# Two heads' K and V instead of three on arrival, the mixer in heads 6 and 7, and an earlier first block of w_out

### Which function is being tuned?

```python
proj = _rmsnorm(h, g_mix) @ w_in                      # D = 2048 -> 4096
u, q, k, v = split(proj)                              # 1024 columns each, 8 heads of 128
# mixer A: trailing means over 2, 4, 8, 16 tokens on four groups of 256 channels, minus the token
a = einsum('blgc,gcd->blgd', mean_g(u) - u, w_pool) * pool_scale
# mixer B: two softmax maps per head, block-causal mask, T5 bias
w = softmax(q1 k1' * s + bias) - lam * softmax(q2 k2' * s + bias)
b = rmsnorm(w @ v, g_subln) * (1 - lambda_init)
h = h + concat([a, b]) @ w_out
h = h + (silu(n @ w_gate) * (n @ w_up)) @ w_down      # n = rmsnorm(h, g_ffn), D_FF = 5632
y = rmsnorm(h, g_final)
# also returned: k, v of the new tokens and the last 15 rows of the pooling group
```

### Which lines change?

Heads 0 and 1 get their K and V on arrival (products of 256 columns); head 2's K and V become filler of head 0, and so on, so that head 7's are filler of head 5. The mixer blocks are filler of heads 6 and 7, four each, the groups in the order 3, 2, 1, 0. `ktm` and the w_out and feed-forward buffers are placed anew, and `wo[0]` is loaded once head 7's last cache keys are turned. Four tiles of block 0 are opened over 15 of the 16 blocks of 128 weight rows before head 7's output is turned, and closed after it. In the start, x's first tile is issued ahead of the parameters and `gbc` behind x's second; the bias table is spread for heads 0 and 1 late in arrival and for heads 2 to 7 after the caches of head 0, and the first three weight slices are issued later.

```diff
-NKV = 3
+NKV = 2
+
+MIX = {6: (6, 7, 4, 5), 7: (2, 3, 0, 1)}
+BLOCKS = MIX[6] + MIX[7]
+TURN = {j: i for i, j in enumerate(BLOCKS)}
+LAST = BLOCKS[-1]
...
-        own += [(("pad",), 9000), (("pad",), 9000)] + [(("uo", 3, dc, t), 500) for dc in range(2) for t in range(3)]
+        own += [(("pad",), 6000)] + [(("uo", 0, dc, t), 500) for dc in range(2) for t in range(3)]
...
-    wk3 = sb("wk3", [128, 16, 384], BF16)
-    wv3 = sb("wv3", [128, 16, 384], BF16)
+    wk2 = sb("wk2", [128, 16, 256], BF16)
+    wv2 = sb("wv2", [128, 16, 256], BF16)
...
-                    mm = pe.matmul(bkf(b)[0:R, 0:384], lhsT=src[:, c, :], rhs=w[:, c, :], start=(c == 0), stop=(c == 15))
+                    mm = pe.matmul(bkf(b)[0:R, 0:256], lhsT=src[:, c, :], rhs=w[:, c, :], start=(c == 0), stop=(c == 15))
...
+
+        pe.wait_ge(d_wo[0], 16)
+        for tt in range(4):
+            b, v = take(("o", 0, tt), tt)
+            wait_all(v)
...
+            for c in range(15):
+                pe.matmul(bkf(b), lhsT=abT[:, c, tt * 128:(tt + 1) * 128], rhs=wo[0][:, c, :], start=(c == 0), stop=False)
         o_turned(7, 0)
         o_turned(7, 1)
...
+        for tt in range(4):
+            pe.matmul(bkf(tt), lhsT=abT[:, 15, tt * 128:(tt + 1) * 128], rhs=wo[0][:, 15, :], start=False, stop=True).then_inc(full[tt], 1)
...
         for i, (cb, tt) in enumerate(OUT):
+            if i < 4:
+                continue
...
-        w_issue(0)
-        for i in range(2):
-            pool.wait_ge(*gone[("r8", i)])
-        pool.dma_start(out=r8d.ap(), in_=r8[:]).then_inc(d_r8d, 16)
-        pool.wait_ge(d_r8d, 16)
-        pool.dma_start(out=rscr.ap(), in_=bass.AP(r8d, 0, [[LTOT, 8], [0, 128], [1, LTOT]])).then_inc(d_rscr, 16)
-
-        pool.wait_ge(*gone["ohc"])
-        w_issue(1)
-        w_issue(2)
...
+            if x == 5:
+                for t in range(2):
+                    pool.wait_ge(*gone[("r8", t)])
+                pool.dma_start(out=r8d.ap(), in_=r8[:]).then_inc(d_r8d, 16)
+                w_issue(0)
+            if x == 6:
+                pool.wait_ge(d_r8d, 16)
+                pool.dma_start(out=rscr.ap()[0:2], in_=bass.AP(r8d, 0, [[LTOT, 2], [0, 128], [1, LTOT]])).then_inc(d_rscr, 16)
+            if x == 8:
+
+                pool.wait_ge(*gone["ohc"])
+                w_issue(1)
+                w_issue(2)
...
+        pool.dma_start(out=rscr.ap()[2:8], in_=bass.AP(r8d, 2 * LTOT, [[LTOT, 6], [0, 128], [1, LTOT]])).then_inc(d_rscr2, 16)
         pool.dma_start(out=wp[:], in_=w_pool.ap().rearrange("g (cc p) d -> p g cc d", p=128)).then_inc(d_wp, 16)
...
-                    if kind == "um" and lab[1] == 7:
-
-                        b, nf = use[lab[:3]]
-                        pool.wait_ge(full[b], nf)
-                        for x in range(3):
-                            pool.wait_ge(d_kst[x], kst_sent[x])
-                        wo_issue(0)
...
+                elif kind == "ct" and lab[2:] == (1, 2):
+
+                    b, nf = use[lab]
+                    pool.wait_ge(full[b], nf)
+                    for x in range(3):
+                        pool.wait_ge(d_kst[x], kst_sent[x])
+                    wo_issue(0)
...
+        sp.dma_start(out=xs[0][:], in_=xin.ap()[R_SAMP:R_SAMP + 128, :]).then_inc(d_xs[0], 16)
...
-        for n in range(NXS):
-            x_load(n)
+
+        x_load(1)
+        sp.dma_start(out=gbc[:], in_=gmix.ap().partition_broadcast(128)).then_inc(d_g, 16)
+        x_load(2)
...
-        b, nf = use[("um", 7, 2)]
+        b, nf = use[("um", LAST, 2)]
         sp.wait_ge(full[b], nf)
         sp.dma_start(out=hres[:, 0:4, :], in_=bass.AP(xin, 128 * D, [[D, 128], [256 * D, 4], [1, D]])).then_inc(d_h[0], 16)
```

More of the change, by code:

```diff
@@ L158, in _mixer @@
         out += main(j) + late
-        late = (result(j // 2 - 1) if j % 2 == 0 and j else []) + sums(j)
+        late = (result(j // 2 + 1) if j % 2 == 0 and j < 6 else []) + sums(j)
     return out, late
@@ L169, in _beside @@
         return rest + _keys_values(h + NKV)
-    blocks = {5: (0, 1, 2), 6: (3, 4, 5), 7: (6, 7)}
-    late = _mixer(blocks[h - 1])[1] if h > 5 else []
-    main, own = _mixer(blocks[h])
+    late = _mixer(MIX[6])[1] if h == 7 else []
+    main, own = _mixer(MIX[h])
     if h == 7:
-        own += [(("pad",), 9000), (("pad",), 9000)] + [(("uo", 3, dc, t), 500) for dc in range(2) for t in range(3)]
+        own += [(("pad",), 6000)] + [(("uo", 0, dc, t), 500) for dc in range(2) for t in range(3)]
         return main[:5] + late + main[5:] + own
@@ L219 @@
     SLICES += [("q", _h + 1)] if _h < 7 else []
-    SLICES += [("k", _h + NKV), ("v", _h + NKV)] if _h < 8 - NKV else [("u", _j) for _j in {5: (0, 1, 2), 6: (3, 4, 5), 7: (6, 7)}[_h]]
+    SLICES += [("k", _h + NKV), ("v", _h + NKV)] if _h < 8 - NKV else [("u", _j) for _j in MIX[_h]]
 SLICE_AT = {x: i for i, x in enumerate(SLICES)}
@@ L296, in build_program @@
     Kb = sb("Kb", [128, 10, 128], BF16)
-    Kb3 = [Kb[:, 3 * i:3 * i + 3, :] for i in range(3)]
+    Kb3 = [Kb[:, 2 * i:2 * i + 2, :] for i in range(3)]
+    ktm = [sb(f"ktm{i}", [128, 17, 128], BF16) for i in range(2)]
     QT = [sb(f"QT{i}", [128, NQ], BF16) for i in range(2)]
@@ L329, in build_program @@
     PT = [sb(f"pt{i}", [128, 1024], BF16) for i in range(4)]
-    ktm = [sb(f"ktm{i}", [128, 17, 128], BF16) for i in range(2)]
     kcT = [sb(f"kcT{i}", [128, 2064], BF16) for i in range(2)]
@@ L359, in build_program @@
     hres = sb("hres", [128, 9, D], F32, 39 * K)
-    wo = [sb(f"wo{i}", [128, 16, 512], BF16, 111 * K + i * 16 * K) for i in range(4)]
-    wgu = [sb(f"wgu{i}", [128, 16, 2, 256], BF16, 175 * K + i * 16 * K) for i in range(2)]
+    wo = [sb(f"wo{i}", [128, 16, 512], BF16, 123 * K + i * 16 * K) for i in range(4)]
+    WG = (196352, 111 * K)
+    wgu = [sb(f"wgu{i}", [128, 16, 2, 256], BF16, WG[i]) for i in range(2)]
     n2T = abT
[L365 to L373, removed]
+    gbcF = sb("gbcF", [128, D], F32, 111 * K)
+    xbF = sb("xbF", [128, D], BF16, 119 * K)
+    junkF = sb("junkF", [128, D], BF16, 187 * K)
+    actT = [sb(f"actT{i}", [128, 4, NQ], BF16, 127 * K + i * 9216) for i in range(2)]
+    sgt = [sb(f"sgt{i}", [128, 512], F32, 145 * K + i * 2048) for i in range(2)]
+    wd = [sb(f"wd{i}", [128, 4, D], BF16, 149 * K + i * 16 * K) for i in range(2)]
+    gbcH = sb("gbcH", [128, D], F32, 181 * K)
+    junkH = sb("junkH", [128, 1024], BF16, 189 * K)
     score = nc.alloc_psum_tensor("score", [128, 2048], F32)
@@ L393, in build_program @@
     s_seq, s_oh, s_r8, s_st0 = sem("dve_step"), sem("onehot_cols"), sem("r8_ready"), sem("state_zero")
-    d_par, d_oh, d_r8d, d_rscr, d_st, d_g = sem("d_par"), sem("d_oh"), sem("d_r8d"), sem("d_rscr"), sem("d_st"), sem("d_g")
+    d_par, d_oh, d_r8d, d_rscr, d_rscr2, d_st, d_g = sem("d_par"), sem("d_oh"), sem("d_r8d"), sem("d_rscr"), sem("d_rscr_late"), sem("d_st"), sem("d_g")
     d_xs = [sem(f"d_xs{i}") for i in range(NXS)]
@@ L451, in build_program @@
     for _i in STORED:
-        CASTS += [CASTS[-1] + 1, CASTS[-1] + 3]
+        CASTS += [CASTS[-1] + 1, CASTS[-1] + 2]
     NST = len(CASTS) - 1
@@ L503, in kv_new @@
                 pe.wait_ge(*gone[("xt", n, half)])
-            for key, w, d_ in (("nk", wk3, d_wk), ("nv", wv3, d_wv)):
+            for key, w, d_ in (("nk", wk2, d_wk), ("nv", wv2, d_wv)):
                 b, v = take((key, n), ring(8))
@@ L520, in k_new_turned @@
             wait_all(v)
-            for x in range(3):
+            for x in range(2):
                 mm = pe.transpose(bkb(b)[:, 128 * x:128 * x + R], Kb3[n % 3][0:R, x, :], ident_b[0:R, 0:R])
@@ L620, in block_state @@
         def block_state(j):
-            u = ubuf[j % 3]
-            pe.wait_ge(s_u, j + 1)
+            u = ubuf[TURN[j] % 3]
+            pe.wait_ge(s_u, TURN[j] + 1)
             b = filler(("us", j))
@@ L631, in group_out @@
                 pe.wait_ge(d_wp, 16)
-                pe.wait_ge(s_p, 2 * g + 2)
+                pe.wait_ge(s_p, 2 * (3 - g) + 2)
             b = filler(lab)
@@ L791, in pe_program @@
                     project(lab)
+        pe.wait_ge(d_wo[0], 16)
+        for tt in range(4):
+            b, v = take(("o", 0, tt), tt)
+            wait_all(v)
+            if tt == 0:
+                for dc in range(2):
+                    for t in range(3):
+                        pe.wait_ge(*gone[("uo", 0, dc, t)])
+            for c in range(15):
+                pe.matmul(bkf(b), lhsT=abT[:, c, tt * 128:(tt + 1) * 128], rhs=wo[0][:, c, :], start=(c == 0), stop=False)
         o_turned(7, 0)
@@ L796, in pe_program @@
         pe.wait_ge(*gone[("ot", 7, 1)])
[L797 to L800, removed]
+        for tt in range(4):
+            pe.matmul(bkf(tt), lhsT=abT[:, 15, tt * 128:(tt + 1) * 128], rhs=wo[0][:, 15, :], start=False, stop=True).then_inc(full[tt], 1)
+        r0[0] = 4
         def normed_turned(tt, banks=None):
@@ L904, in kv_out @@
                     st = staged(2 * STORED.index(n) + x, 1)
```

(58 more changed lines are left out.)

### What does the profiler show before the change?

The page is one execution under the profiler, slowest core; times in us unless marked ns, Lnnn a source line. Parts: engine busy times, 40 slices in busy tenths (PEclk is TensorE's granted clock), DMA queues, the critical chain, the costliest instruction groups (busy, mean ns, idle before and its releaser), DMA issues.

```text
span 2044.0 us, 36635 instructions; the slowest of 8 cores (2018.4 to 2044.0 us)
## 1 busy us (share of the span) xinstructions
PE 1859.6 (91%) x14232; PEld 1042.6 (51%) x14232; DVE 764.7 (37%) x1520; ACT 472.9 (23%) x744; POOL 186.6 (9%) x242
## 2 busy tenths in 40 slices
PE   2799899999998875899989999999999999999995
PEld 1465677767754443344445444454545454444542
DVE  3362244344345465234103342515151423324158
ACT  2453344444444444032100000000000000000004
POOL 1102122121111000100100000000000000000000
PEclk9899899999999987899999999999999999999998
DMA  9855765676477426940776264453453553635204
GB/s 200 184 182 72 79 75 57 78 74 67 63 66 73 37 23 144 207 62 21 106 101 83 42 83 71 54 83 57 68 83 42 83 68 57 83 54 72 42 1 185
DMA packets 256991, 167.67 MB, mean 82 GB/s; under 512 B 125473, under 2 KB 245729, under 8 KB 251944
## 3 DMA queue, kind: packets, MB, share of 16 engines
q0 software_dynamic: 231888, 114.06, 45.4%
q1 hardware_dynamic: 24936, 51.26, 7.8%
HBM read 257.89 MB, written 21.45 MB: 137 GB/s over the span
## 4 chain that ended last, share of the span: by engine, by line
PE 78%; DMA 7%; DVE 7%; issue 4%; ACT 3%; POOL 0%; DVEq 0%; SPq 0%; ACTq 0%; POOLq 0%
PE score L844 16%; PE score L847 16%; PE bank L863 16%; PE bank L603 5%; PE bank L616 3%; PE score L818 3%; PE bank L731 3%; PE bank L818 2%; DMA xs<-xin 2%; DMA wgu<-w_up 2%; PE bank L587 2%; PE bank L510 2%; PE score L689 2%; PE bank L758 2%; PE score L510 2%
## 5 line engine op out<-in xcount | busy, mean ns | idle before, releaser
L844 PE MATMUL score<-abT,wgu 128*128 128x512 bf16 (+1 forms) x2112 | 369.0, 328 | 15.3 <-DMA wgu<-w_up 9.0
L847 PE MATMUL score<-abT,wgu 128*128 128x512 bf16 (+1 forms) x2112 | 364.7, 326 | 0.0
L863 PE MATMUL bank<-wd,actT 128*128 128x512 bf16 x1584 | 344.3, 379 | 11.0 <-DVE hres L1392 7.3
L1368 DVE TENSOR_TENSOR actT<-score,sgt 128x512 bf16<-128x512 f32 x132 | 73.7, 558 | 632.8 <-ACT sgt L1046 632.8
L1392 DVE TENSOR_TENSOR hres<-bank,hres 128x512 f32<-128x512 f32 x396 | 271.6, 691 | 69.0 <-PE bank L863 68.4
L844 PEld LDWEIGHTS score<-abT,wgu 128*128 128x128 bf16 x2112 | 179.2, 98 | 191.4 <-issue 22.2
L1046 ACT ACTIVATE sgt<-score 128x512 f32<-128x512 f32 x132 | 64.8, 491 | 915.4 <-PE score L847 915.4
L847 PEld LDWEIGHTS score<-abT,wgu 128*128 128x128 bf16 x2112 | 178.9, 98 | 166.2
L863 PEld LDWEIGHTS bank<-wd,actT 128*128 128x128 bf16 x1584 | 153.9, 98 | 198.2 <-issue 14.8
L960 ACT ACTIVATE pt<-score,cols 128x1024 bf16<-128x1024 f32 x128 | 141.7, 1113 | 219.9 <-PE score L689 113.0
L731 PE MATMUL bank<-kv,pt 128*128 128x129 bf16 x1024 | 80.4, 221 | 28.0 <-ACT pt L960 13.0
(11 more groups left out here) (253 smaller groups left out, 1660.7 us busy)
## 6 DMA issues: line engine op xcount, KB each, us to landing
wgu<-w_gate POOLq DMA_DIRECT2D x22, 1024.0 KB, 10.2
wgu<-w_up POOLq DMA_DIRECT2D x22, 1024.0 KB, 14.4
wd<-w_down POOLq DMA_DIRECT2D x11, 2048.0 KB, 14.5
xs<-xin SPq DMA_DIRECT2D x17, 1024.0 KB, 11.1
w<-w_in POOLq DMA_DIRECT2D x26, 512.0 KB, 9.4
y<-hres SPq DMA_DIRECT2D x9, 1024.0 KB, 3.9
ktm<-ck POOLq DMA_DIRECT2D x16, 512.0 KB, 7.8
vc<-cv POOLq DMA_DIRECT2D x16, 512.0 KB, 11.7
```

The source lines that it names most:

```text
L844: mm = pe.matmul(bkf(bA)[:, 0:n], lhsT=wgu[pair % 2][:, c, 0, sub * 128:(sub + 1) * 128], rhs=n2T[:, c, c0:c0 + n], start=(c == 0), stop=( ...
L847: mm = pe.matmul(bkf(bB)[:, 0:n], lhsT=wgu[pair % 2][:, c, 1, sub * 128:(sub + 1) * 128], rhs=n2T[:, c, c0:c0 + n], start=(c == 0), stop=( ...
L863: mm = pe.matmul(bkf(b), lhsT=actT[g % 2][:, i, tt * 128:(tt + 1) * 128], rhs=wd[g % 2][:, i, cb * 512:(cb + 1) * 512], start=(i == 0), st ...
L1368: dve.tensor_tensor(out=actT[g % 2][:, i, c0:c0 + n], in0=bkf(b)[:, 0:n], in1=sgt[k[0] % 2][:, 0:n], op=ALU.mult).then_inc(free[b], 1)
```

### How fast was the old version?

| | before |
|---|---|
| time, median of 3 runs | 2045.62 us (2043.74 to 2198.74) |
| the profiled execution's own time | 2045.16 us |
| span of the profile, slowest core | 2044.0 us (cores 2018.4 to 2044.0) |
| TensorE busy | 1859.6 us, 91% |
| VectorE busy | 764.7 us, 37% |
| ScalarE busy | 472.9 us, 23% |
| GpSimd busy | 186.6 us, 9% |
| DMA | 167.67 MB, mean 82 GB/s |

### What was expected?

Arrival was taken as bound by the DMA engines up to 104 us, then by TensorE to 179 us. 50 us gained minus 3, 5 and 5 is 37 us: predicted 2009 us, range 1988 to 2034 us.

### Did it help?

Run time went up by 0.58%.

The changed kernel takes 2060.92 us, the median of its runs, against 2048.39 us for the kernel before on the same chip. The ratio is 1.0058 with a 95% interval of 1.0038 to 1.0077: 0.6% slower, some 12 us. Executions in which the cores of one die ran at a lower granted clock count in these medians but not in any ratio. The profiled execution has a span of 2056.0 us on its slowest core (2022.3 to 2056.0 us over the eight), against 2044.0 us.

The account below looks back on a forecast made before the run.

Parts of the forecast that it names:

- the 3 us for the work put back into the heads: Heads 5 to 7: one head's K and V, about 32 us of TensorE work, comes back but costs only about 3 us.
- Arrival: While tokens arrive: narrower products give back 31 to 33 us, about 18 us of TensorE waiting goes; ends about 50 us earlier.
- Head 0: Head 0, already waiting for DMA, also gets the weight slices and the late broadcast: 5 us lost.
- The end of head 7: Opened tiles fill a 6.11 us wait but delay the output's turn; TensorE waits some 15 us for w_out's second block: 5 us lost.
- The way to the other side: x tiles no faster than 6 us each, head 0 and w_out's second block losing 15 us apiece: about 2055 us.

### Why was the prediction wrong?

I forecast 2009 us, 37 us less. The kernel became 12 us slower, above all because three quarters of the work that left arrival came back as time in heads 5 to 7. By medians over the cores, each step of the sum:

| step | forecast, us | measured, us |
|---|---|---|
| arrival up to the first query product | -50 | -39.9 |
| head 0 | +5 | +12.4 |
| heads 1 to 4 | 0 | +0.9 |
| heads 5 to 7, where one head's K and V work ends up | +3 | +24.6 |
| from head 7's attention to the first gate product | +5 | +7.5 |
| the rest | 0 | +2.1 |
| sum | -37 | +7.6 |

**The step that failed is the 3 us for the work put back into the heads**: "It takes the place of three mixer blocks in head 5, and these move to heads 6 and 7, where TensorE had room; so I count only about 3 us of it." Heads 5 to 7 became 24.6 us longer, which is 21.6 of the 44.6 us by which the sum is off. I had seen idle time there and taken it for room. Before the change those heads held 50.0 us of TensorE idle time and 196.1 us of work; after it 42.1 us of idle time and 229.0 us of work. Of 32.9 us of added work, 7.9 us lie in former idle time. TensorE's instructions stand in one list, and the idle time comes where one of them waits: for VectorE, which has adds of the mixer's trailing sums, 1.5 us each, in its own list ahead of what TensorE needs (7.52 us at one such place), or for ScalarE (9.04 us at one place before; 4.75 us after, where it empties the mixer's output banks). Filler elsewhere in the list leaves such a wait as it is; that is how I read it, for no run moved filler to the place of a wait. With these adds left out the same change cost heads 5 to 7 35.4 us, with them 24.6 us: what room there was, the adds had made, and it was 11 us. **This is the main cause of the outcome: of the 32.9 us of work put back, 24.6 us came back as longer heads.** With only the two-head arrival and the moved mixer (start order and w_out as before) the kernel took 2056.08 us, 0.6% more than before, and not the 2010 to 2030 us of a kernel whose heads have room.

**Arrival: right in kind, too large by 10 us.** By medians over the cores TensorE's busy time in it fell by 32.6 us, as the widths say, and its first product came 5.0 us earlier (27.1 in place of 32.0 us). But of some 22 us of waiting I expected 18 to go, and after that first product the waiting fell only from 23.2 to 21.0 us. On the slowest cores the first V product still waited for its weights, 7.0 us in place of 7.3, one tile of x still came late while the bias table was spread, 8.8 us in place of 7.9, and at 5.2 us per tile, where TensorE has 4.5 us of work, 1.3 us of waiting came for every second tile. Of the 39.9 us, 12 to 16 are the new start order's, and they are a loan: with the start order of before, arrival took 158.0 us in place of 142.4, and head 0 82.6 us in place of 96.8.

**Head 0: right mechanism, size off.** I had counted 5 us for the loads that were pushed into it; they cost 12.4 us. TensorE stood 15.85 us for the first cache keys on the slowest core, 1.95 us before. Over the eight cores this wait was 2.0 to 18.1 us, so it is not the whole cost: on core 7 it was 2.71 us, and a late weight slice held TensorE for 4.28 us. The slices were issued 8 us ahead of the caches, and all of them were under way together.

**The end of head 7: right about the late block, half blind as to its cause.** I forecast that the turn of head 7's output would stand behind the opened tiles and that TensorE would then wait some 15 us for w_out's second block, a loss of 5 us in all; it waited 14.16 us, and the stage lost 7.5 us. But the loss is not only the opened tiles'. The first half of the residual, 4 MB, is loaded when the last mixer block is through. In two queue rows on the slowest cores, before and after:

```profile
791.32 0.40 SPq L1650 DMA_DIRECT2D hres<-xin  x1
```

```profile
814.67 0.40 SPq L1671 DMA_DIRECT2D hres<-xin  x1
```

Head 7's attention ended at 814.5 us before and at 824.6 us after, so this load started 23 us ahead of the end and now starts 10 us ahead of it. It does not meet w_out's second block itself (by medians it has landed 5.5 us into the stage, and the block is issued at 15.8 us); it holds up the residual's second half, which lands 3.8 us later than before, while the block is under way. By medians the block landed 33.3 us into the stage before and 38.1 us after, and 38.0 us with no tile opened but the load in full. With that load cut to 1/16 and no tile opened it landed at 31.3 us, the stage fell back to 147.9 us and the kernel to a ratio of 1.0004 (0.9979 to 1.0029) to the kernel before. So the returned work explains why nothing was gained, and this stage why the sum ended above zero. The prediction had no word on the residual's load, although its trigger was in the diff.

**The way to the other side** that I named, x at 6 us a tile and 15 us lost twice, was not the one. Tiles of x came every 5.2 us. The other side was reached through the term that I had thought the safest.

The clock adds to the price of such waits. After a wait of 2.40 us in head 7, 24 products of 512 columns took 7.84 us, the first dozen of them at the lower granted level of 1.2 GHz and 427 ns apart, the last at 2.4 GHz and 215 ns apart; after 3.56 us of waiting at the end of head 6, eight took 3.59 us and not 1.90. The Trainium skill, "TensorE: Matmul & The Clock Gate", section "Wait — 56ns, not 53.3ns?", gives 426.7 ns from start to start for 512 columns at the lower clock and 215.7 ns at the higher. The trace agrees, with 427 and 215 ns. But the clock does not explain the longer heads: by medians the granted clock of head 7 was 0.84 before and 0.90 after, that of head 6 0.97 and 0.93.

What stays open: why heads 6 and 7 of the changed kernel take 104 and 101 us on two cores of the profile and about 100 and 96 us on most others. The granted clock in head 7 was 0.84 on such a core and 0.91 on core 0, but no run took this apart. Nor did any run return the K and V work without also moving the mixer blocks, so the two share the 24.6 us. The 2.1 us in the rest were not followed either.

### What carries over to other kernels?

Idle time of an engine that works through one list is not yet room for moved work; probably it is only where the work can stand at the very place of the wait. Count, stage by stage, busy and idle time apart, and assume that added work lengthens the stage in full until a run shows otherwise (here 24.6 us for 32.9 us of it). Work moved from a stage in which TensorE is busy into one in which it waits for others gains only what it hides. And when a block that triggers loads is moved, follow the loads: here 4 MB came 13 us nearer to the next stage's weights and cost it 3 us with the opened tiles and about 8 us without them.

### What was not expected of the hardware?

A small spread of a table from DRAM to DRAM, 544 KB with each row repeated 128 times, took 18.3 us from issue to landing on core 6 of the changed kernel, while a 1 MB tile of x took 6.0 us in the median; the tile of x issued 7 us ahead of the spread took 18.54 us. In each of three kernels (the start order of before in the changed kernel, the changed kernel, the kernel before) one tile of x came late while a spread was under way, by 16.95, 8.77 or 7.9 us of TensorE's time on the cores read (over all cores of the changed kernel, from under 2 us on one to 8.77 us). One or two weight slices were under way at the same time each time, and no run left the spread out, so how much of this is the spread's own is not known.
